# An inference step on eight cores: normalisation, tables and constants of the front stage moved between engines

## The edit

- The reciprocal roots become diagonal matrices `dg`, and a matrix product of the fp32 tile with its diagonal turns and scales it at once. Gain and shift are then per partition: `modT`, the modulation rows turned by TensorE, applied while 512 columns are evicted from PSUM, even blocks of channels on ScalarE and odd ones on VectorE. Tile 16 has its own gains per sequence.
- Eight tiles of `x` are held. All of `uT` is evicted by ScalarE. The modulation rows no longer pass through DRAM here.
- LC and the zeroing of CP, WP and LC go from GpSimd to VectorE.
- A table is the sine of a sum of two turns: VectorE adds and wraps, ScalarE takes the sine. Before it was made on GpSimd out of products of factor sines and cosines.
- `wU` is loaded into the buffer `wad[0]` after the third modulation product.

The core of the diff:

```diff
-        gs = [mk("gs_bc%d" % i, [128, D]) for i in range(2)]
+        modT = mk("modT", [128, 16, 17])
+        wU = wad[0]
-        NX = 3
+        NX = 8
-        hr = [mk("hr%d" % i, [128, D], BF16) for i in range(2)]
+        dg = [mk("dg%d" % i, [128, 128]) for i in range(NX)]
...
+                def table_out(qq):
+                    for ti in range(2):
+                        e.wait_ge(s_ts, 2 * qq + ti + 1)
+                        e.dma_start(out=K.scr_tab[:, ti, qq * 4:(qq + 1) * 4, :], in_=E[ti][:].rearrange("p (a c) -> p a c", c=256)).then_inc(s_to[ti], 16)
                 for t in range(NX, NT):
-                    e.wait_ge(s_h, t - NX + 1)
+                    e.wait_ge(s_tr, 8 * ((t - NX) // 4 + 1))
                     e.dma_start(out=xt[t % NX][:], in_=K.x[t * 128:(t + 1) * 128, :]).then_inc(s_x[t % NX], 16)
+                    if t == 11 or t == 15:
+                        table_out(t // 4 - 2)
+                table_out(2)
+                table_out(3)
+                e.wait_ge(s_to[0], 64)
+                e.wait_ge(s_to[1], 64)
...
-                e.memset(CP[:], 0.0).then_inc(s_zero, 1)
-                e.memset(WP[0], 0.0).then_inc(s_zero, 1)
-                e.memset(WP[1], 0.0).then_inc(s_zero, 1)
-                e.memset(K.LC[:], 0.0).then_inc(s_zero, 1)
                 load_ada(2)
                 load_ada(3)
+                e.wait_ge(s_mps, 3)
...
-                for jg in range(4):
-                    for ri in range(2):
-                        x_, y_ = (CTr, CTi) if ri == 0 else (nCTi, CTr)
-                        if n:
-                            e.wait_ge(s_lc, n)
-                        e.tensor_tensor(lv[0], p2(APr, 2 * jg + 1), w2(x_[:]), ALU.mult).then_inc(s_lc, 1)
-                        e.tensor_tensor(lv[1], p2(APi, 2 * jg + 1), w2(y_[:]), ALU.mult).then_inc(s_lc, 1)
-                        n += 2
-                        e.wait_ge(s_lc, n)
-                        for gi in range(2):
-                            sl = slice(gi * 64, (gi + 1) * 64)
-                            e.tensor_tensor(K.LC[sl, 2 * jg:2 * jg + 2, ri, :, gi * 16:(gi + 1) * 16], lv[0][sl], lv[1][sl], ALU.subtract).then_inc(s_lc, 1)
-                            n += 1
...
-                        e.tensor_tensor(v0, a0, b0, ALU.mult).then_inc(s_tb, 1)
-                        e.tensor_tensor(v1, a1, b1, ALU.mult).then_inc(s_tb, 1)
-                        m += 2
-                        e.wait_ge(s_tb, m)
-                        e.tensor_tensor(E[ti][:], E[ti][:], tp1[:], op).then_inc(s_tb, 1)
...
+                e.wait_ge(s_mrow, 4)
+                for i in range(16):
+                    ins = e.transpose(pb[0][:, i * 17:(i + 1) * 17], mrow[i // 4][:, (i % 4) * 128:(i % 4 + 1) * 128], ident[0:17, 0:17])
+                ins.then_inc(s_rtp, 1)
...
+                def turn(b):
+                    for k in range(8):
+                        g = 8 * b + k
+                        if b == 0 and k == 0:
+                            e.wait_ge(s_modT, 1)
+                        if b == 0 and k == 1:
+                            e.wait_ge(s_wc, 3)
+                        if b == 0 and k == 2:
+                            e.wait_ge(s_kc, 12)
+                        if g >= 4:
+                            e.wait_ge(s_eva if g % 2 == 0 else s_evd, (g - 4) // 2 + 1)
+                        for tt in range(4):
+                            t = 4 * b + tt
+                            if k == 0:
+                                e.wait_ge(s_dg, t + 1)
+                            ins = e.matmul(pb[g % 4][:, tt * 128:(tt + 1) * 128], xt[t % NX][:, k * 128:(k + 1) * 128], dg[t % NX][:], start=True, stop=True)
+                        ins.then_inc(s_tr, 1)
+                def turn_sample():
+                    e.wait_ge(s_dg, 17)
+                    e.wait_ge(s_eva, 16)
+                    e.wait_ge(s_evd, 16)
+                    for k in range(8):
+                        ins = e.matmul(pb[k // 4][:, (k % 4) * 128:(k % 4 + 1) * 128], xt[0][:, k * 128:(k + 1) * 128], dg[0][:], start=True, stop=True)
+                        if k % 4 == 3:
+                            ins.then_inc(s_tr, 1)
...
+                turn(0)
+                for b in range(1, 4):
+                    turn(b)
+                    proj(b - 1)
+                turn_sample()
+                proj(3)
+                proj(4)
...
+                def table(qq):
+                    for ti in range(2):
+                        e.wait_ge(s_ta, 2 * qq + ti + 1)
+                        e.activation(E[ti][:], E[ti][:], AF.Sin, scale=-6.28318, bias=nhalf[:, 0:1]).then_inc(s_ts, 1)
+                def evict(b):
+                    for k in range(0, 8, 2):
+                        g = 8 * b + k
+                        e.wait_ge(s_tr, g + 1)
+                        if g == 0:
+                            e.wait_ge(s_modT, 1)
+                        e.activation(hT[:, k, b * 512:(b + 1) * 512], pb[g % 4], AF.Identity, bias=modT[:, k, 0:1], scale=modT[:, 8 + k, 0:1]).then_inc(s_eva, 1)
+                def u_evict(b):
+                    t0, tn = TBS[b]
+                    for q in range(4):
+                        e.wait_ge(s_ups, 4 * b + q + 1)
+                        e.copy(uT[:, q, :, t0 // 8:(t0 + tn) // 8], pb[4 + q][:, 0:tn].rearrange("p (c s) -> p s c", s=8)).then_inc(s_ua, 1)
...
+                evict(0)
+                for b in range(1, 4):
+                    if b > 1:
+                        for t in range(4 * b, 4 * b + 4):
                             square(t)
+                            root(t)
+                    evict(b)
+                    u_evict(b - 1)
+                    if b < 3:
+                        table(b)
+                square(16)
+                root(16)
+                u_evict(3)
+                table(3)
+                u_evict(4)
...
+                def lc_group(jg):
+                    nonlocal n
+                    e.wait_ge(s_v, n)
+                    for i, (A_, C_) in enumerate(((APr, CTr), (APi, CTi), (APr, nCTi), (APi, CTr))):
+                        e.tensor_tensor(wv[i], p2(A_, 2 * jg + 1), w2(C_[:]), ALU.mult).then_inc(s_v, 1)
+                    n += 4
+                    for ri in range(2):
+                        e.wait_ge(s_v, n - 2 + 2 * ri if ri == 0 else n)
+                        for gi in range(2):
+                            sl = slice(gi * 64, (gi + 1) * 64)
+                            e.tensor_tensor(K.LC[sl, 2 * jg:2 * jg + 2, ri, :, gi * 16:(gi + 1) * 16], wv[2 * ri][sl], wv[2 * ri + 1][sl], ALU.subtract).then_inc(s_v, 1)
+                            n += 1
+                def table_angle(qq):
+                    f16 = F[:, 0, 4 * qq:4 * qq + 4, :].unsqueeze(3).to_broadcast([128, 4, 16, 16])
+                    for ti in range(2):
+                        f1 = F[:, 1 + ti, 4 * qq:4 * qq + 4, :].unsqueeze(2).to_broadcast([128, 4, 16, 16])
+                        if qq:
+                            e.wait_ge(s_to[ti], 16 * qq)
+                        tt(E[ti][:].rearrange("p (a b c) -> p a b c", b=16, c=16), f16, f1, ALU.add)
+                    for ti in range(2):
+                        e.wait_ge(s_v, n - 1 + ti)
+                        e.scalar_tensor_tensor(E[ti][:], E[ti][:], 1.0, E[ti][:], ALU.is_ge, ALU.subtract).then_inc(s_ta, 1)
+                def diag(t):
+                    e.wait_ge(s_sd, t + 1)
+                    e.reciprocal(ss(t), ss(t)).then_inc(s_rc, 1)
+                    if t >= NX:
+                        e.wait_ge(s_tr, 8 * ((t - NX) // 4 + 1))
+                    e.wait_ge(s_rc, t + 1)
+                    e.tensor_scalar(dg[t % NX][:], ident[:], ss(t), None, ALU.mult).then_inc(s_dg, 1)
+                def evict(b):
+                    for k in range(1, 8, 2):
+                        g = 8 * b + k
+                        e.wait_ge(s_tr, g + 1)
+                        if g == 1:
+                            e.wait_ge(s_modT, 1)
+                        e.tensor_scalar(hT[:, k, b * 512:(b + 1) * 512], pb[g % 4], modT[:, 8 + k, 0:1], modT[:, k, 0:1], ALU.mult, ALU.add).then_inc(s_evd, 1)
...
+                lc_group(0)
+                for t in range(4):
+                    diag(t)
+                mod_row(3)
+                for t in range(4, 8):
+                    diag(t)
+                lc_group(1)
+                evict(0)
+                table_angle(1)
+                evict(1)
+                for t in range(8, 12):
+                    diag(t)
+                lc_group(2)
+                evict(2)
+                table_angle(2)
+                for t in range(12, 16):
+                    diag(t)
+                evict(3)
+                diag(16)
+                lc_group(3)
+                e.wait_ge(s_v, n)
+                for h in range(2):
+                    e.wait_ge(s_tr, 33 + h)
+                    gs_ = modT[:, 8 + 4 * h:12 + 4 * h, 1:17].unsqueeze(3).to_broadcast([128, 4, 16, 8])
```

(167 more changed lines are left out.)

56 lines of the change are left out of this document (6 added, 50 removed).

## What the kernel has to compute

```python
def rms_norm(x, g):
    y = x * lax.rsqrt(jnp.mean(x * x, axis=-1, keepdims=True) + EPS)
    return y * g

mod = silu(c) @ w_ada + b_ada                 # (n, 6 * 1024)
shift_m, scale_m, gate_m, shift_f, scale_f, gate_f = split(mod, 6)
h = rms_norm(x, norm1_g) * (1 + scale_m) + shift_m
z = h @ w_in                                  # s5_u is z[..., :512]
# s5_scan: a_bar = exp(lam * dt); b_bar = (a_bar - 1) / lam * B
# h_t = a_bar * h_(t-1) + b_bar u_t;  y = real(C h) + D u
# then GLU, gMLP branch, gates, w_out, residual, second norm, conv FFN, residual, final norm
```

## Baseline

| what | us |
|---|---|
| median of 3 runs | 1515.07 (1513.86 to 1516.05) |
| profiled execution, time | 1510.66 |
| profiled execution, span of the slowest core | 1509.0 |
| spans of the 8 cores | 1484.0 to 1509.0 |
| busy in the span: TensorE, VectorE | 1070.6, 864.0 |
| busy in the span: ScalarE, GpSimd | 528.5, 534.7 |

### Its profile

How to read it: one execution, slowest core, us unless ns; L and a number is a source line. 1 busy time by engine, 2 the same in 40 slices (tenths; PEclk the granted TensorE clock), 3 DMA queues, 4 the chain that set the end, 5 groups by cost and what they waited for, 6 DMA issues and landing times. The chain is left out here.

```text
span 1509.0 us, 18041 instructions; the slowest of 8 cores (1484.0 to 1509.0 us)
## 1 busy us (share of the span) xinstructions
PE 1070.6 (71%) x5909; PEld 530.0 (35%) x5909; DVE 864.0 (57%) x1301; ACT 528.5 (35%) x779; POOL 534.7 (35%) x417
## 2 busy tenths in 40 slices
PE   0631565765404772999995576198899999999797
PEld 0430233332202331444442133143344445555443
DVE  5889845455501563444442399356676249999422
ACT  2212441444401882333331133144443125555111
POOL 3699401102100544112110133446454236555122
PEclk9965785666766995999998699699999999999899
DMA  7713419235055003434323644599975357774132
GB/s 126 107 42 124 140 51 151 49 63 93 16 30 68 1 1 40 36 30 38 37 25 96 156 170 165 111 94 138 131 74 53 112 120 79 68 71 43 35 113 98
DMA packets 184269, 120.51 MB, mean 80 GB/s; under 512 B 134878, under 2 KB 169410, under 8 KB 184031
## 3 DMA queue, kind: packets, MB, share of 16 engines
q0 software_dynamic: 151568, 58.77, 34.3%
q1 hardware_dynamic: 32608, 60.58, 13.8%
HBM read 149.58 MB, written 23.74 MB: 115 GB/s over the span
## 5 line engine op out<-in xcount | busy, mean ns | idle before, releaser
L1503 PE MATMUL pp<-hT,wu 128*128 128x512 bf16 (+1 forms) x1408 | 312.5, 382 | 31.9 <-DMA wu<-w_up 31.9
L1503 PEld LDWEIGHTS pp<-hT,wu 128*128 128x128 bf16 x1408 | 136.3, 98 | 198.9 <-issue 40.5
L1515 PE MATMUL pp<-wdn,aT 128*128 128x512 bf16 x748 | 163.3, 381 | 3.9 <-DVEq L1689 3.9
L1405 POOL TENSOR_TENSOR aT<-Cg,Cv 128x1024 bf16<-128x1024 f32 (+1 forms) x44 | 103.4, 2349 | 68.8 <-DVE Cv L1619 36.8
L1515 PEld LDWEIGHTS pp<-wdn,aT 128*128 128x128 bf16 x748 | 73.5, 98 | 93.1 <-issue 6.2
L1263 PE MATMUL pp<-wo,mergedT 128*128 128x512 bf16 x272 | 70.1, 418 | 33.0 <-DMA wo<-w_out 33.0
L1417 POOL TENSOR_TENSOR x1t<-x1t,yt 128x512 f32<-128x512 f32 x34 | 43.0, 1266 | 134.5 <-DVE yt L1656 134.5
L1139 PE MATMUL pp<-hT,wga 128*128 128x512 bf16 (+1 forms) x320 | 67.0, 353 | 15.7 <-DMA wyb<-w_gm_out 15.7
L767 PE MATMUL pp<-uT,KC 128*128 128x272 bf16 x144 | 28.0, 332 | 69.2 <-ACT fin_p L816 64.8
L1181 DVE SCALAR_TENSOR_TENSOR tB<-pp,bgl,tB 128x512 f32<-128x512 f32 (+1 forms) x40 | 26.8, 670 | 83.6 <-PE pp L1149 63.3
L1250 POOL TENSOR_TENSOR xtB<-xtB,yg 128x1024 f32<-128x1024 f32 x17 | 39.8, 2344 | 97.8 <-DVE yg L1303 97.8
(11 more groups left out here) (310 smaller groups left out, 2192.7 us busy)
## 6 DMA issues: line engine op xcount, KB each, us to landing
wu<-w_up POOLq DMA_DIRECT2D x88, 256.0 KB, 5.7
xt<-x SPq DMA_DIRECT2D x17, 512.0 KB, 4.3
xtB<-x SPq DMA_DIRECT2D x17, 512.0 KB, 3.4
x_scratch<-xtB SPq DMA_DIRECT2D x17, 512.0 KB, 2.7
x1t<-x_scratch SPq DMA_DIRECT2D x17, 512.0 KB, 3.6
y<-x1t SPq DMA_DIRECT2D x17, 512.0 KB, 2.6
wadB<-w_ada POOLq DMA_DIRECT2D x8, 1024.0 KB
wdn<-w_down POOLq DMA_DIRECT2D x8, 704.0 KB, 19.0
```

The costliest lines, as they stand in the source:

```text
L1405: e.tensor_tensor(aT[:, i, 0:m], Cg[n % 2][:, 0:m], Cv[n % 2][:, 0:m], ALU.mult).then_inc(s_at, 1)
L1503: ins = e.matmul(ps[:, c0:c0 + n_], W[:, k, half, :], h2T[:, k, t0 + c0:t0 + c0 + n_], start=(k == 0), stop=(k == 7))
L1515: ins = e.matmul(ps[:, h * 512:(h + 1) * 512], aT[:, kc, loc:loc + 128], wdn[:, kc, h * 512:(h + 1) * 512], start=(kc == 0), stop=(kc == 21))
```

## A guess before measuring

VectorE bounds the front stage until about 210 us; relieved, it leaves TensorE to set the pace from 104 us: 104 + 33 + 36 + 12 = 185 us, 38 earlier than 223.5. Predicted time 1477 us, range 1460 to 1494.

## On the chip

New time over old: 1.0042, so close to no change.

| kernel | median us | lowest to highest | runs |
|---|---|---|---|
| before | 1516.26 | 1513.86 to 1518.03 | 6 |
| changed | 1521.74 | 1520.98 to 1525.46 | 6 |

The ratio of changed to before is 1.0042, with a 95% interval of 1.0028 to 1.0055: slower by 5.5 us, where 1477 us were forecast. In some executions the cores of one die show a lower granted clock and take some per cent longer; every median, ratio and interval of this document leaves those out. The profiled execution took 1521.15 us, its slowest core 1519.6 us.

The account below looks back on a forecast made before the run.

Parts of the forecast that it names:

- its two normalisation passes: Front stage, VectorE: 80.7 us of passes with the slowdown taken away, some 62 us of other work given in return.
- the slowdown beside GpSimd: Front stage, VectorE: without GpSimd at work, WP subtractions fall from 1.25 us each to about 0.7, saving 9 us.
- the turned gains: Front stage: ready near 104 us, 98 from VectorE's work plus about 6 for ScalarE's table sines and LA copies.
- 33 us of fp32 products: Front stage, TensorE after the turned gains: 136 fp32 products at 0.24 us each set the pace.
- 36 us of projection: Front stage, TensorE: the projection at 33.7 us and its short part at 1.9 us.
- one wait for tiles of x, the last evictions and the last table: Rest of the front stage, beyond TensorE's products and projection: about 12 us more.
- the 185 forecast: Front stage's end: 104 + 33 + 36 + 12 = 185 us.
- the 38 us: Front stage's end: 38 us earlier than 223.5 us, with the unchanged stages behind starting as much earlier.
- The strongest rival: Front stage, theory B of the experiments: TensorE's products or summed work set the pace; time stays near 1521.7 us.
- the way to the other side: Front stage: half-clock fp32 products, unhidden weight loads, late x tiles add 42 us and waits; about 1520 us; slower: 0.03.

## Review

### Why the prediction was wrong

It said: VectorE is relieved of its two normalisation passes and of the slowdown beside GpSimd. That was right. VectorE's work in the front stage fell from 170.4 to 122.5 us. With GpSimd at rest a subtraction of 64x512 fp32 elements took 0.69 us instead of 1.25. The Trainium skill, "GPSIMD Engine Reference", section "Specifications", says that GpSimd shares its SBUF interfaces with VectorE and that operations with two SBUF inputs are met by that; the trace agrees, as the pass with two inputs took 4.89 us while GpSimd computed and 1.28 us afterwards.

It said: the turned gains are ready near 104 us. The first diagonal product, which waits for them, began at 108.2 us, 4 us late. TensorE stood 7.7 us for the last modulation row: its product was done at 98.0 us, but VectorE ran its first LC group and four diagonals first and took it up at 104.1 us. No run moved these. The first normalisation had begun at 112.5 us before the change, so this half of the stage gained 4 us, half of what was expected.

It said: from there TensorE sets the pace, with 33 us of fp32 products and 36 us of projection. The sum was about right, in part by luck: 69 us against 76.2 of TensorE busy. The fp32 products took 45.7 us, 12.7 more than forecast, and the projection 31.3, about 4 less. With both orders turned (below) the stretch took 67.6 us of busy time, at a granted clock of 0.90 instead of 0.76. But TensorE did not set the pace.

It said: one wait for tiles of x, the last evictions and the last table cost about 12 us more. **This is the step that failed.** The end took 6.4 us, but the waits took 35.6 us, 42.0 in all for the 12 forecast. They were not waits for x: TensorE waited for evictions and for diagonals. With 108.2 us for the start, 76.2 of work, 35.6 of waits and 6.4 for the end (226.4), the stage ended at 226.5 us in the profile, 41.5 us later than the 185 forecast, and all of the saving was gone. The prediction summed each engine's work and took the longest sum; it did not lay the programs of SyncE, ScalarE and VectorE side by side for one block. They have two orders in them that tie the engines to one another, and table loads that lengthen the second:

- SyncE issues the first table's stores behind loads that wait for the first turned block. The sines were ready at 85.2 us, the stores went out at 120.4 us, VectorE's next angles waited for the buffer until 129.9 us, and VectorE's evictions stood behind the angles. TensorE stood 13.0 us. With the stores issued ahead of the loads and nothing else changed the wait was 2.1 us and the stage ended 14.0 us earlier.
- ScalarE has the next four squares and roots behind the evictions of the projection and behind two sines. They release the diagonals, so that a block could not begin before the last one was wholly evicted: twice 9.7 us of waits. With squares and roots put ahead, and nothing else changed, the stage ended 19.9 us earlier and the kernel took 1494.1 us, 18.9 below the kernel before on that chip.
- In each of these two waits ScalarE loads its tables twice, once for the sine and once for the root, 1.28 us each. The Trainium skill, "ScalarE: Activation LUTs", section "What ACT_TABLE_LOAD costs", states 1283 ns for the load and 2.66 us for a whole switch; the load agrees, but here the activation before ended at 148.50 us, the load ran from 148.51 for 1.28 us and the next activation began at 149.81, so a switch cost 1.3 us and not 2.7.

**The main cause, then, is the order of work inside SyncE's and ScalarE's programs.** With both orders turned and the same work, the kernel took 1484.7 us against 1513.0 for the kernel before on the same chip (ratio 0.9823, 0.9782 to 0.9863), and the front stage ended at 192.3 us instead of 225.6. That is 31 of the 38 us by which the forecast had the stage end earlier, so most of the relief that it saw is real and was lost in the waits. What these orders hold up is the added table work: with the orders as they are, but the table work of three quarters of the tables left out, the stage ended at 195.1 us. The tables cost so much only where they stand. The strongest rival, that the fp32 products or the mere sum of work fill the stage, does not hold: the work was the same in both.

It said as the way to the other side: products at half the clock with weight loads unhidden, 0.55 us each. The time did end on that side, at about the 1520 us named, but mostly by another road, so the match is luck. The diagonal products took 0.33 us of busy time each (41.9 us for 128), which with the last eight is 12.7 of the 42 us it named; the waits lay in between.

The changed kernel is slower than the one before by little, but in both sets of runs: by 5.5 us (ratio 1.0042, 1.0028 to 1.0055), and again by a ratio of 1.0035 (1.0013 to 1.0057). Only a part of it is placed: the stage ends 2.0 and 1.1 us later in two pairs of profiles. The remaining 3 us or so lie behind the front stage in instructions that did not change, and their cause stays open.

### What to carry to other kernels

When work is moved off the engine that bounds a stage, the stage can come to be bounded by a cycle through the engines' programs and no longer by an engine's sum, as it did here (35.6 us of waits with no engine full). Write down for one block, in program order, what each engine does between two of its hand-overs, and look for an item that waits for the next block while the last one needs something behind it. A store that frees a buffer does not belong behind a load that waits for later work on the same queue. What releases the next block (here squares and roots) goes ahead of what only finishes the last one.

### What the runs showed of the hardware

- The waits were paid twice, as the granted clock fell in them (below). After the wait of 13.0 us the next 24 records of fp32 products ran at about 0.5 (1.2 GHz) and took 5.35 us; after a wait of 2.1 us, with the first table's stores issued ahead, they ran at 1.00 (2.4 GHz) and took 2.92 us. The stretch from the first diagonal product to the last projection held 76.2 us of TensorE work at a granted clock of 0.76, and 67.6 us for the same instructions at 0.90 with most of the waits gone. The windows of the changed kernel for the second wait and for the block and projection after it (columns as above: PE, PEld, DVE, ACT, POOL busy, granted clock, DMA share, GB/s):

```profile
147.80:160.00 12.20, 2.51 (x8) 1.73 (x8) 2.15 (x9) 10.69 (x17) 0.00 (x0) 0.63 0.37 148
160.00:175.70 15.70, 15.70 (x90) 11.66 (x90) 12.50 (x16) 4.88 (x7) 0.00 (x0) 0.85 0.10 34
```
- A small cast (128x16, fp32 to int32) took 1.28 us on VectorE while GpSimd computed and 0.17 us with GpSimd at rest, though it has one input; an addition from PSUM (17x512) took 0.68 us in both. The largest case stands at the start of the kernel before: a copy of 16x128 on VectorE took 7.92 us, from 7.56 to 15.48 us, while GpSimd zeroed buffers, the last of them until 15.41 us. In the changed kernel, where GpSimd has none of this work, the same copy took 0.21 us.
- The stretch from the front stage to the merge stage took 364.1 us and 370.6 us as a median of cores in two profiles of the same kernel, a difference of 6.5 us, which is more than the whole effect of this change. One profile of each kernel is not enough to place a difference of 5 us there.
